# One place and step per group for every kind of piece, in the common list of a fused decoder layer

## The chip, the cores and the metric

The kernel runs on the 8 cores of one Trainium2 chip. Every core holds the whole set of weights and does its own eighth of the tokens; the cores don't talk to each other. The time is the device time of the slowest core, in microseconds (us). The three runs of the kernel before gave 959.8, 961.13 and 963.23 us, a median of 961.13 us.

Engines are named as the profile names them: PE is TensorE (matmul), PEld its weight loads, DVE is VectorE, ACT is ScalarE, POOL is GpSimd, SP is SyncE. SP's queue here only issues transfers; POOL computes and issues transfers too.

## The reference

One layer of a hybrid decoder, on a prompt of 16384 tokens and 128 samples of 8 tokens each, width 1024. Cut to what matters:

```python
h = rmsnorm(x, g_pre_mix)
q, k, v, u = split(h @ w_in)                    # 8 query heads, 2 kv heads, 512 pooling channels
attn = sink_attention(rope(q), rope(k), v)      # causal, window 128, a sink logit per head
pooled = pool_mix(u) @ pool_w * pool_scale      # trailing means over 2, 4, 8, 16, less the token
mix = concat(rmsnorm(attn), rmsnorm(pooled)) @ w_out
x = x + rmsnorm(mix)
x = x + rmsnorm(relu(rmsnorm(x) @ w_up) ** 2 @ w_down)      # 1024 -> 4096 -> 1024
x = x + sigmoid(x @ w_ple_gate + b) * (p @ w_ple)
```

Beside y it returns the new key, value and pooling states of the prompt and of the samples.

## The kernel before, in words

A core has 18 tiles of 128 tokens: one halo tile ahead of its stretch of the prompt, 16 prompt tiles and one tile of samples. They are worked in six groups of three tiles (`GT`): group 0 holds the halo, the first prompt tile and the samples (so its second half has 256 columns, not 384), groups 1 to 5 three prompt tiles each. Activations stay transposed, 128 features on the partitions and up to 384 tokens on the free axis.

The work of a group is cut into *pieces*, named by kind, group and number; "up 1.4" is the fifth up piece of group 1. The first part of a group: `xs` (squares of x, 8 pieces), `xm` and `xr` (sum over the partitions on PE, and 1/rms on ACT), `h` (8), `q` (2), `k`, `u` (4), `v` (products on PE), `qr`, `kr` (rope on DVE), `ue`, `ve` (moves out of PSUM on ACT), `pool` (4, trailing sums on DVE), `pmm` (4) with `pe` (squares and a move), `qk`, `ex`, `mk` (scores on PE, exp on ACT, causal mask on POOL), `pv` with `pd`, `pl`, `pn`, `ps`, `pa` (weighted sums and division by their weight), `cmP`, `cpr`, `cmA`, `car`, `ct` (the two norms of the concatenation), `out` (8) and `oe` (squares), `m2` with `mr` (norm), `m3` (residual add), `m4` (squares), `m5` with `hr` (norm), `m6` (input of the second part). The second part: `up` (32), `re` (relu on ACT, square on DVE), `down` (32 quarter columns), `fe` (8), `dm` with `fr` (norm), `x3` (residual add on DVE and POOL), `xb` (bf16 copy on ACT), `gate` (8) and `tn` (tanh on ACT, products on DVE, add and store of y on POOL).

All pieces stand in one list, `ORDER`. `order()` (lines 119 to 133) gives each piece a number and sorts. Every engine walks the same list and does its own share of every piece that concerns it, so the list sets the program order of each engine, and the engines meet only in semaphores. Each `Signal` (line 143) counts up in the order of the list. An instruction whose wait isn't met holds up everything behind it on its engine. A number in the list is a rank and not a time.

The numbers come from three shared paces: `PACE0` for the first parts of groups 0, 1 and 2 (each shifted and stretched), `PACE` for those of groups 3, 4 and 5, one period of 129 after another, and `TIME` for the second parts, of which groups 1, 2 and 3 have one pattern.

The big weights (out, up, down, gate: 2, 8, 8 and 2 blocks of 1 MB in bf16) pass through a ring of buffers (`NRING` = 3, and two more places early on, in `ff` and in the third x buffer). A block's first use in group 0 or 1 is a *cast*: a transfer that POOL issues, which reads float32 and writes bf16 into a place of the ring; SP then writes the block back to memory (`scr_...`, line 1335) and later uses are fetches of 1 MB by SP (line 1297). Four blocks (`MEM`, the `cm` pieces, line 1230) are cast from memory to memory. A cast or a fetch waits until the place's last block is used up and written back (`block_done`, line 491). A cast's position on POOL is two ring pieces behind the last use of the block before it, in the order of the list; SP takes fetches, write-backs, the loads of x (line 1290; that of group 2 waits for the block up 0.0 to be used up and stands at up 0.5) and the copies of the old sample states (`old`, lines 1329 and 1330) in the order of the list as well. PSUM: three banks for the second part (`mlp_bank`), four for products of the first part, one for the sums (`stat_mm`). Squares go through three buffers `sq` (line 773) to adds on POOL (line 515, `accX`, `accP`, `accB`).

Of the kernel before, what the change touches and what calls it, by code (L numbers as in the profile page):

```python
# [53 lines left out]
def first_part(a, t, f, P, ahead):  # L54

    n, nt = len(steps(a)), len(RT[a])
    o = [(P["tab"] if a else TIME["tab0"], ("tab", a, 0)), (P["xm"], ("xm", a, 0)), (P["xm"] + 1, ("xr", a, 0)),
         (P["m2"], ("m2", a, 0)), (P["m2"] + 1, ("mr", a, 0)), (P["m5"], ("m5", a, 0)), (P["m5"] + 1, ("hr", a, 0)),
         (P["v"], ("v", a, 0)), (P["ve"], ("ve", a, 0)), (P["cmP"], ("cmP", a, 0)), (P["cmP"] + 1, ("cpr", a, 0)),
         (P["cmA"], ("cmA", a, 0)), (P["cmA"] + 1, ("car", a, 0))]  # L60
    for j, (kind, i) in enumerate((("q", 0), ("q", 1), ("k", 0))):
        o += [(P["q"] + P["q_step"] * j, (kind, a, i)), (P["qr"] + P["q_step"] * j, (kind + "r", a, i))]
    for c in range(8):
        o += [(P["xs"] + P["xs_step"] * c, ("xs", a, c)), (P["h"] + 0.65 * c, ("h", a, c)),
              (P["out"] + P["out_step"] * c, ("out", a, c)), (P["oe"] + P["out_step"] * c, ("oe", a, c)),
              (P["m3"] + P["m3_step"] * c, ("m3", a, c)), (P["m4"] + P["m3_step"] * c, ("m4", a, c)),
              (P["m6"] + 0.65 * c, ("m6", a, c))]
    for c in range(4):
        o += [(P["u"] + P["u_step"] * c, ("u", a, c)), (P["ue"] + P["u_step"] * c, ("ue", a, c)),
              (P["pool"] + P["pool_step"] * c, ("pool", a, c)), (P["pmm"] + P["pmm_step"] * c, ("pmm", a, c)),  # L70
              (P["pe"] + P["pmm_step"] * c, ("pe", a, c)), (P["ctP"] + 0.6 * c, ("ct", a, 4 + c)),
              (P["ctA"] + 0.6 * c, ("ct", a, c))]
    for j in range(2 * n):
        q = P["qk"] + P["qk_step"] * j
        o += [(q, ("qk", a, j)), (q + P["ex"], ("ex", a, j)), (q + P["mk"], ("mk", a, j))]
    for i in range(nt):
        for kind in ("pv", "pd", "pl", "pn", "ps", "pa"):
            o.append((P[kind] + P["pv_step"] * i, (kind, a, i)))
# [1426 lines left out]
```

## Time and profile before

| what | value |
|---|---|
| median of 3 runs | 961.13 us (959.8 to 963.23) |
| profiled execution, first to last instruction (span) of the slowest core | 954.2 us (core 4) |
| what the median has beyond that span | 6.9 us |
| spans of the 8 cores | 943.6 to 954.2 us |
| PE busy | 810.5 us, 85% of the span, 5134 matmuls |
| DVE, ACT, POOL busy | 495.0, 404.0, 410.6 us |
| shares of the chain that ended last | PE 55%, DVE 13%, DMA 11%, issue 9%, POOL 7%, ACT 4% |

The page gives the span of the profiled execution and no other time of its own; what lies around the span is taken from the median. Times in the trace count from the span's start. A matmul record's end is modelled, so a busy PE is not PE at its peak; an idle PE is idle.

### The profile page before, as it was taken

To read this page: it belongs to the slowest core of one execution; us is meant where nothing else is said; L and a number is where in the kernel's file an instruction comes from. 1 tells how busy PE (TensorE), PEld (TensorE's weight loads), DVE (VectorE), ACT (ScalarE), POOL (GpSimd) and SP (SyncE) were. 2 spreads that over 40 slices of the span, in tenths; PEclk is the share of its full clock that TensorE was granted. 3 is DMA by queue.
4 is the path that set the end of the run, shared out by engine and by line. 5 is a ranking of instruction groups with operands and counts; after the bars stand their busy time and mean duration, and the time that the engine had idled before them with its cause. 6 is when DMAs were issued, how large, how long until landed. Compare 5 with 4: busy or idle time off the path is not lost.

```text
span 954.2 us, 17287 instructions; the slowest of 8 cores (943.6 to 954.2 us)
## 1 busy us (share of the span) xinstructions
PE 810.5 (85%) x5134; PEld 469.7 (49%) x5134; DVE 495.0 (52%) x883; ACT 404.0 (42%) x846; POOL 410.6 (43%) x464
## 2 busy tenths in 40 slices
PE   0746777968777899989999989999989999999965
PEld 0424434643554656445656445656445666656533
DVE  2767974788144454463756463756463540250062
ACT  3244454436235440645640645640645531341132
POOL 3145643465266320637630637630637421220165
PEclk9957869997998999999999999999999999999988
DMA  8999968998984672336742336752434766666852
GB/s 216 173 208 165 136 176 245 178 222 223 249 247 141 243 240 97 131 132 245 247 175 97 129 136 244 246 173 96 140 134 179 245 204 197 205 199 207 195 199 101
DMA packets 28185, 176.79 MB, mean 185 GB/s; under 512 B 4512, under 2 KB 5792, under 8 KB 9760
## 3 DMA queue, kind: packets, MB, share of 16 engines
q1 hardware_dynamic: 20368, 138.84, 43.4%
q0 software_dynamic: 7296, 35.98, 21.1%
q10 hardware_dynamic: 432, 0.86, 0.4%
q8 instruction: 46, 0.75, 0.3%
q14 instruction: 43, 0.35, 0.1%
HBM read 176.00 MB, written 32.90 MB: 219 GB/s over the span
## 4 chain that ended last, share of the span: by engine, by line
PE 55%; DVE 13%; DMA 11%; issue 9%; POOL 7%; ACT 4%; DVEq 0%; ACTq 0%; POOLq 0%; SPq 0%
PE ps L734 22%; PE ps L719 17%; PE ps L552 4%; DMA xbuf<-xin 3%; DMA ring<-scr_up 3%; PE ps L745 2%; DMA ring<-w_down 2%; PE ps L525 2%; PE ps L560 2%; POOL accX L515 2%; DMA ring<-scr_gate 2%; POOL accP L515 2%; PE ps L699 1%; DVE mixb L1158 1%; DMA ring<-w_up 1%
## 5 line engine op out<-in xcount | busy, mean ns | idle before, releaser
L734 PE MATMUL ps<-h1T,ring 128*128 128x384 bf16 (+1 forms) x1536 | 248.7, 318 | 8.1 <-DMA ring<-w_down 6.0
L719 PE MATMUL ps<-rot,ring 128*128 128x384 bf16 (+1 forms) x1440 | 235.7, 322 | 12.5 <-DMA ring<-scr_up 4.6
L734 PEld LDWEIGHTS ps<-h1T,ring 128*128 128x128 bf16 x1536 | 148.7, 98 | 100.6 <-issue 16.9
L719 PEld LDWEIGHTS ps<-rot,ring 128*128 128x128 bf16 x1440 | 140.1, 98 | 106.2 <-issue 23.6
L1178 DVE TENSOR_TENSOR h1T<-hr 128x384 bf16<-128x384 bf16 (+1 forms) x192 | 103.3, 546 | 134.9 <-ACT hr L913 134.4
L515 POOL TENSOR_TENSOR accB<-accB,sq 128x384 f32<-128x384 f32 (+1 forms) x42 | 43.0, 1023 | 275.9 <-ACT sq L773 275.3
L913 ACT ACTIVATE hr<-ps 128x384 bf16<-128x384 f32 (+1 forms) x192 | 88.3, 468 | 100.5 <-PE ps L719 92.9
L515 POOL TENSOR_TENSOR accP<-accP,sq 128x384 f32<-128x384 f32 (+1 forms) x102 | 104.2, 1022 | 32.5 <-ACT sq L773 28.2
L699 PE MATMUL ps<-catT,ring 128*128 128x384 bf16 (+1 forms) x352 | 63.7, 328 | 16.1 <-DVE catT L1152 8.9
L745 PE MATMUL ps<-rot,ring 128*128 128x384 bf16 (+1 forms) x384 | 68.7, 321 | 4.1 <-DMA ring<-scr_gate 2.4
L1266 POOL TENSOR_TENSOR xbuf<-xbuf,mixb 128x384 f32<-128x384 f32 (+1 forms) x48 | 49.2, 1029 | 43.9 <-DVE mixb L1158 43.9
L1158 DVE SCALAR_TENSOR_TENSOR mixb<-mixb,gcol,RX 128x384 f32<-128x384 f32 (+1 forms) x48 | 42.6, 906 | 36.8 <-ACT RX L765 36.8
L552 PE MATMUL ps<-rot,wi 128*128 128x384 bf16 (+1 forms) x288 | 54.5, 342 | 7.9 <-DVE rot L1041 5.3
L773 ACT ACTIVATE sq<-xbuf 128x384 f32<-128x384 f32 (+1 forms) x84 | 41.7, 509 | 41.7 <-POOL xbuf L1266 24.6
L1189 DVE SCALAR_TENSOR_TENSOR th<-th,ps 128x384 f32<-128x384 f32 (+1 forms) x48 | 25.4, 530 | 63.6 <-ACT th L945 63.6
L699 PEld LDWEIGHTS ps<-catT,ring 128*128 128x128 bf16 x352 | 34.5, 101 | 43.3 <-issue 26.7
L1270 POOL TENSOR_TENSOR ff<-ff,xbuf 128x384 f32<-128x384 f32 (+1 forms) x40 | 42.7, 1083 | 30.0 <-DVE ff L1183 30.0
L773 ACT ACTIVATE sq<-ps 128x384 f32<-128x384 f32 (+1 forms) x102 | 48.4, 475 | 13.6 <-PE ps L677 11.4
L745 PEld LDWEIGHTS ps<-rot,ring 128*128 128x128 bf16 x384 | 37.5, 99 | 31.0 <-issue 10.6
L515 POOL TENSOR_TENSOR accX<-accX,sq 128x384 f32<-128x384 f32 x35 | 35.6, 1017 | 35.5 <-ACT sq L773 30.3
L1276 POOL TENSOR_TENSOR ff<-ff,th 128x384 f32<-128x384 f32 (+1 forms) x40 | 38.3, 960 | 28.2 <-DVE th L1189 27.9
L823 ACT ACTIVATE ubuf<-ps 128x384 f32<-128x384 f32 (+1 forms) x24 | 11.3, 472 | 88.3 <-PE ps L560 83.2
(150 smaller groups left out, 1002.6 us busy)
## 6 DMA issues: line engine op xcount, KB each, us to landing
ring<-scr_dn SPq DMA_DIRECT2D x42, 1024.0 KB, 5.5
ring<-scr_up SPq DMA_DIRECT2D x40, 1024.0 KB, 6.7
ring<-scr_gate SPq DMA_DIRECT2D x12, 1024.0 KB, 5.0
ring<-scr_out SPq DMA_DIRECT2D x9, 1024.0 KB, 5.9
xbuf<-xin SPq DMA_DIRECT2D x5, 1536.0 KB, 8.5
ring<-w_down POOLq DMA_DIRECT2D x6, 1024.0 KB, 14.1
scr_dn<-ring SPq DMA_DIRECT2D x6, 1024.0 KB, 8.0
y<-ff POOLq DMA_DIRECT2D x16, 384.0 KB, 5.0
```

Source lines behind the costliest of these rows:

```text
L515: e.tensor_tensor(out=a[:, 0:n], in0=a[:, 0:n], in1=sq_of(ev)[:, 0:n], op=ALU.add).then_inc(s_acc.sem, 1)
L552: last = e.matmul(ps[:, pair + ab, 0:N - lo], lhsT=wi[:, a + ab, k, :], rhs=rot_of(g, N)[:, k, lo:N], start=(k == 0), stop=(k == 7))
L699: last = e.matmul(ps[:, 3 + i % 4, 0:M], lhsT=buf[:, (i % 4) * 1024 + k * 128:(i % 4) * 1024 + k * 128 + 128], rhs=v8(catT, M)[:, k, :], s ...
L719: last = e.matmul(ps[:, mlp_bank((kind, g, i)), 0:M], lhsT=buf[:, k * 512 + (i % 4) * 128:k * 512 + (i % 4) * 128 + 128], rhs=rot_of(g, M) ...
L734: last = e.matmul(ps[:, bank, 0:M], lhsT=buf[:, k * 128:(k + 1) * 128], rhs=h1T[:, k, 0:M], start=(k == 0), stop=(k == 31))
L745: last = e.matmul(ps[:, mlp_bank(("gate", g, i)), 0:M], lhsT=buf[:, (i % 4) * 1024 + k * 128:(i % 4) * 1024 + k * 128 + 128], rhs=rot_of(g ...
L773: e.activation(out=sq_of(ev)[:, 0:n], in_=src, func=AF.Square).then_inc(s_sq.sem, 1)
L913: e.activation(out=hr[n % 3][:, 0:M], in_=ps[:, mlp_bank(("up", g, i)), 0:M], func=AF.Relu).then_inc(s_relu.sem, 1)
L1158: e.scalar_tensor_tensor(out=v, in0=v, scalar=gcol[:, 24 + i:25 + i], in1=RX[:, 0:M], op0=ALU.mult, op1=ALU.mult).then_inc(s_mx.sem, 1)
L1178: e.tensor_tensor(out=h1T[:, i, 0:M], in0=h, in1=h, op=ALU.mult).then_inc(s_h1.sem, 1)
L1266: e.tensor_tensor(out=v, in0=v, in1=v8(mixb, M)[:, i, :], op=ALU.add).then_inc(s_x2.sem, 1)
L1270: e.tensor_tensor(out=v, in0=v, in1=x_real(g)[:, i, :], op=ALU.add).then_inc(s_x3.sem, 1)
```

## The change

The three paces go. A table `PLAN` holds a start and a step for every kind of piece of every group; six kinds (`SPLIT`) have a pair of their own for each half, quarter or so of their pieces. `order()` takes start + step times the number within the part, and sorts as before. The set of 1698 pieces is the same, no instruction is added or taken away, and the waits are built by the same code from the new list; the counter `s_dn` is filled in the order of the down pieces instead of that of the fe pieces.

```diff
-def first_part(a, t, f, P, ahead):
...
-PACE = {
...
+SPLIT = {"up": 16, "re": 16, "down": 8, "gate": 4, "tn": 4, "ct": 4}
+
+
+def families():
+
+    out = []
+    for g in range(NG):
+        n, nt = 2 * len(steps(g)), len(RT[g])
+        for kind in ("tab", "xm", "xr", "v", "ve", "k", "kr", "cmP", "cpr", "cmA", "car", "m2", "mr", "m5", "hr", "dm", "fr"):
+            out.append((kind, g, 1))
+        out += [("q", g, 2), ("qr", g, 2)]
+        out += [(kind, g, 4) for kind in ("u", "ue", "pool", "pmm", "pe")]
...
+        out += [(kind, g, 32) for kind in ("up", "re", "down")]
+    out += [(kind, 0, 1) for kind in ("esk", "pwp", "wpl", "wpp", "so", "old", "tbs", "tbc")]
+    return out + [("cm", 0, 4)]
+
+
+PLAN = {
+    ("tab", 0, 0): (25.39, 0.0), ("xm", 0, 0): (56.78, 0.0), ("xr", 0, 0): (-193.25, 0.0), ("v", 0, 0): (87.28, 0.0),
...
+    ("old", 0, 0): (2004.85, 0.0), ("tbs", 0, 0): (-21.12, 0.0), ("tbc", 0, 0): (16.3, 0.0),
+    ("cm", 0, 0): (261.14, 0.52), ("tab", 1, 0): (205.59, 0.0), ("xm", 1, 0): (153.24, 0.0),
...
+}
 
 
 def order():
...
+    o = []
+    for kind, g, n in families():
+        part = SPLIT.get(kind, n)
+        for i in range(n):
+            start, step = PLAN[kind, g, i // part]
+            o.append((start + step * (i % part), (kind, g, i)))
     return [p for _, p in sorted(o, key=lambda e: e[0])]
...
-    s_dn = signal("dn", pieces("fe"))
+    s_dn = signal("dn", [(g, i // 4) for g, i in pieces("down") if i % 4 == 3])
```

What the sorted lists give, engine by engine, in the stretches that the prediction speaks of ("a-b" are pieces a to b of the kind and group):

```
PE, first parts of groups 0 and 1
 before  v0 qk0.0-2 pmm0.0 qk0.3 pmm0.1-2 qk0.4 pmm0.3 qk0.5 pv0.0 cmP0 pv0.1 cmA0 out0.0-2 xm1 out0.3-7 q1.0 m2 0 q1.1
 after   v0 qk0.0-5 pmm0.0-3 cmP0 pv0.0-1 xm1 cmA0 out0.0-7 q1.0-1 m2 0
 before  qk1.6 cmP1 qk1.7 pv1.1 up0.0-2 pv1.2 up0.3-8 cmA1 up0.9-10 out1.0 up0.11 out1.1-2 up0.12 ...
 after   qk1.5-6 up0.0 pv1.0 up0.1 qk1.7 up0.2-6 pv1.1 up0.7-11 pv1.2 up0.12-15 cmA1 out1.0-4 xm2 out1.5 q2.0 out1.6-7 ...
PE, group 0's down and group 1's up
 before  up0.30 qk2.0 up0.31 qk2.1-2 m5 1 pmm2.0 qk2.3 pmm2.1-2 qk2.4 pmm2.3 qk2.5 pv2.0 qk2.6 down0.0 ...
 after   v2 m5 1 pmm2.0 down0.0 qk2.0 pmm2.1 down0.1 pmm2.2 down0.2 qk2.1 pmm2.3 down0.3-4 qk2.2 down0.5 qk2.3 ...
 before  down0.23-31 dm0 up1.0-6 m5 2 up1.7-8 gate0.0 up1.9 gate0.1 up1.10-11 gate0.2 ...
 after   down0.24-31 up1.0-3 dm0 up1.4-11 m5 2 up1.12-15 gate0.0-3 up1.16-17 gate0.4 up1.18 gate0.5 ...
PE, one of the three periods (groups 1 and 3; 2 and 4 and 3 and 5 alike, but for single places)
 before  cmA3 dm1 out3.0-6 gate1.0 out3.7 gate1.1-5 up2.0 gate1.6 up2.1 gate1.7 up2.2-3 m2 3 up2.4-23 m5 3 up2.24-25 xm4 up2.26-31 down2.0-5 q4.0
 after   cmA3 dm1 out3.0-7 gate1.0-7 m2 3 up2.0-31 m5 3 down2.0 xm4 down2.1-6 q4.0-1
POOL, first part of group 0 to that of group 2
 before  ... mk0.3 cm0 pe0.3 mk0.4-5 cm1-2 xs1.1-7 cm3 oe0.1-7 m3 0.0 ...     mk1.4-7 CAST up0.3 xs2.1-5 CAST up0.4 xs2.6-7 ...
 after   mk0.0-5 pe0.1-3 xs1.1-7 CAST up0.3 oe0.1-7 cm0-3 m3 0.0-7 m4 0.1-7   mk1.0-7 xs2.1 CAST up0.4 xs2.2-5 CAST up0.5 xs2.6-7 ...
 (m3 and m4 of group 1: before one by one in turn, after m3 1.0-7 with two casts among them, then m4 1.1-7)
POOL, end of group 0's down
 before  ... m3 2.5 m4 2.4 m3 2.6 fe0.7 m4 2.5 m3 2.7 x3 0.0 ...
 after   ... m3 2.4 fe0.7 m4 2.1 m3 2.5 ...
POOL and ACT, one period
 before  POOL x3 1.0-4 oe3.0 x3 1.5 oe3.1 x3 1.6-7 oe3.2-3 tn1.0 oe3.4 tn1.1 ...     ACT xb1.0-2 oe3.0 xb1.3-4 oe3.1 xb1.5 ... mr3 after re2.3
 after   POOL x3 1.0-7 oe3.0-4 tn1.0-1 oe3.5 tn1.2-3 ...                            ACT oe3.0-3 xb1.0-7 oe3.4 tn1.0-1 ... mr3 re2.0-15
SP
 before  write out0.0, write out0.1, fetch out1.0, new sample states, write up0.0, write up0.1, load x2, write up0.2, fetch out1.1, write up0.3 ...
 after   write out0.0, write out0.1, write up0.0, fetch out1.0, write up0.1, load x2, write up0.2, fetch out1.1, write up0.3, new sample states ...
 before  ... old state copies, fetch gate4.0, fetch gate4.1, fetch gate5.0, fetch gate5.1
 after   ... fetch gate4.0, fetch gate4.1, old state copies, fetch gate5.0, fetch gate5.1
```

## Rows read from the trace of the kernel before

**Rows 1.** the page of the profile: its head, and the transfer engines' busy tenths in 40 slices.
```profile
span 954.2 us, 17287 instructions; the slowest of 8 cores (943.6 to 954.2 us)
...
DMA  8999968998984672336742336752434766666852
```

**Rows 2.** stretches: us, length, busy us of PE PEld DVE ACT POOL, PEclk, transfer share, GB/s.
```profile
120.00:134.00 14.00, 9.31 (x37) 2.10 (x35) 11.54 (x18) 8.50 (x15) 8.98 (x12) 0.50 0.62 229
...
504.00:528.00 24.00, 24.00 (x166) 14.96 (x164) 17.72 (x37) 2.48 (x6) 0.00 (x0) 1.00 0.29 108
```

**Rows 3.** timeline of PE in group 0: start us, us, what [idle before <-releaser].
```profile
60.96 0.37 PE L677 MATMUL ps<-rT,pw 128*128 128x256 bf16 x1 [4.44 <-DVE ubuf L1108]
...
75.05 1.19 PE L525 MATMUL ps<-asum,ones_f 128*128 128x256 f32 x2 [4.48 <-DVE asum L1141]
```

**Rows 4.** timeline of POOL, group 0's masks and group 1's x squares.
```profile
67.03 1.08 POOL L1261 TENSOR_SCALAR_AFFINE_SELECT PT<-PT 128x512 bf16<-128x512 bf16 x1
...
82.96 1.06 POOL L515 TENSOR_TENSOR accX<-accX,sq 128x384 f32<-128x384 f32 x1 [0.20 <-POOL accX L515]
```

**Rows 5.** the chain of work that ended last, 0 to 180: start us, us, what.
```profile
86.78 7.17 DVE rot L1041 x8
...
140.93 14.75 DMA xbuf<-xin
```

**Rows 6.** timeline of PE, group 0's up pieces 0 to 2, and 11.
```profile
134.12 3.67 PE L719 MATMUL ps<-rot,ring_x 128*128 128x256 bf16 x24
...
151.65 1.03 PE L719 MATMUL ps<-rot,ring 128*128 128x256 bf16 x8
```

**Rows 7.** a cast's issue on POOL; then issue to landing of write-backs, median us.
```profile
162.93 0.57 POOL L1210 DMA_DIRECT2D ring<-w_up  x1
...
scr_up<-ring SPq DMA_DIRECT2D x5, 1024.0 KB, 18.7
...
scr_up<-ring_x SPq DMA_DIRECT2D x1, 1024.0 KB, 43.1
```

**Rows 8.** waits of PE over the whole span: total us, times, longest.
```profile
PE ps L734 <- DMA ring<-w_down: 6.0, 3, 2.7
...
PE ps L699 <- DMA ring_ff<-scr_out: 2.8, 1, 2.8
...
PE ps L719 <- DMA ring<-w_up: 2.3, 1, 2.3
```

**Rows 9.** timeline of POOL and PE at the end of group 0's down.
```profile
290.77 0.73 POOL L515 TENSOR_TENSOR accB<-accB,sq 128x256 f32<-128x256 f32 x1
...
291.75 1.19 PE L525 MATMUL ps<-accB,ones_f 128*128 128x256 f32 x2 [7.18 <-POOL accB L515]
```

**Rows 10.** waits of PE in one period, 482 to 625.
```profile
PE ps L525 <- POOL accX L515: 1.3, 1, 1.3
...
PE ps L699 <- ACT sq L773: 1.1, 1, 1.1
...
PE ps L699 <- ACT accP L773: 1.0, 1, 1.0
...
PE ps L719 <- ACT hr L913: 0.9, 1, 0.9
```

**Rows 11.** timeline of POOL and PE at group 1's last gate pieces.
```profile
453.34 1.00 POOL L1276 TENSOR_TENSOR ff<-ff,th 128x384 f32<-128x384 f32 x1 [0.78 <-DVE th L1189]
...
455.08 23.56 PE L719 MATMUL ps<-rot,ring 128*128 128x384 bf16 x144
```

**Rows 12.** timeline of the tail: SP's issue of the state copies, PE's first gate of group 4.
```profile
889.70 0.63 SPq L1329 DMA_DIRECT2D kold_s<-sk_raw  x1
...
910.94 2.72 PE L745 MATMUL ps<-rot,ring 128*128 128x384 bf16 x8 [2.38 <-DMA ring<-scr_gate]
```

**Rows 13.** timeline of DVE: the same copy of 128x16, twice.
```profile
202.28 5.17 DVE L1108 COPY ubuf<-ubuf 128x16 f32<-128x16 f32 x1
...
378.18 0.17 DVE L1108 COPY ubuf<-ubuf 128x16 f32<-128x16 f32 x1
```

More of the change, by code:

```diff
@@ L51, in steps @@
     return out
-def first_part(a, t, f, P, ahead):
[L56 to L78, printed above, removed]
-    return [(t + f * u - (ahead if p[0] in ("xs", "xm", "xr", "h") else 0), p) for u, p in o]
@@ L82, in second_part @@
-def second_part(g, up, ustep, dn, dstep, x3, gt, gstep):
-    o = [(x3 - 2.5, ("dm", g, 0)), (x3 - 1.5, ("fr", g, 0))]
-    for m in range(32):
-        o += [(up + ustep * m, ("up", g, m)), (up + ustep * m + 1.7, ("re", g, m)), (dn + dstep * m / 4, ("down", g, m))]
-    for c in range(8):
-        o += [(dn + dstep * (c + 1) + 0.4, ("fe", g, c)), (x3 + 1.1 * c, ("x3", g, c)), (x3 + 1.8 + 1.1 * c, ("xb", g, c)),
-              (gt + gstep * c, ("gate", g, c)), (gt + gstep * c + 1.7, ("tn", g, c))]
-    return o
@@ new lines, in families @@
+def families():
[6 more added lines that the diff above has]
+        out += [(kind, g, 4) for kind in ("u", "ue", "pool", "pmm", "pe")]
+        out += [(kind, g, 8) for kind in ("xs", "h", "ct", "out", "oe", "m3", "m4", "m6", "fe", "x3", "xb", "gate", "tn")]
+        out += [(kind, g, n) for kind in ("qk", "ex", "mk")]
+        out += [(kind, g, nt) for kind in ("pv", "pd", "pl", "pn", "ps", "pa")]
+        out += [(kind, g, 32) for kind in ("up", "re", "down")]
+    out += [(kind, 0, 1) for kind in ("esk", "pwp", "wpl", "wpp", "so", "old", "tbs", "tbc")]
+    return out + [("cm", 0, 4)]
@@ L114 @@
 }
 def order():
-    T = TIME
-    o = first_part(0, 0, 1.0, PACE0, 0) + first_part(1, T["a1"], T["f1"], PACE0, T["p1"]) + first_part(2, T["a2"], T["f2"], PACE0, T["p2"])
-    o += [(T["cm"] + 9 * j, ("cm", 0, j)) for j in range(4)]
-    o += [(T[k], (k, 0, 0)) for k in ("wpl", "wpp", "so", "old", "esk", "pwp", "tbs", "tbc")]
-    o += second_part(0, T["up0"], T["us0"], T["dn0"], T["ds0"], T["x30"], T["gt0"], T["gs0"])
-    for g in range(1, 4):
-        s = T["s1"] + T["period"] * (g - 1)
-        o += second_part(g, s, T["us"], s + T["dn"], T["ds"], s + T["x3"], s + T["gt"], T["gs"])
-        o += first_part(g + 2, s + T["a"], T["f"], PACE, T["p"])
```

49 lines of the change are left out of this document (37 added, 12 removed), and 84 rows, old and new, of tables (PACE, PACE0, PLAN, TIME).

## The prediction

> **What bounds the kernel now.** I read the page first, then the table of stretches, then PE's waits by period, then the chain of waits, and last each engine's timeline around the places where the chain leaves PE. The page gives a span of 954.2 us, 6.9 us less than the median of the runs (961.13); the sum below is made against the span and the 6.9 us are put back. The page's transfer line [rows 1] stands near full over most of the first twelve slices, some 290 us, and at half from there on. In a stretch of the later periods PE is busy for all 24.00 us [rows 2]: there nothing is to be had. Between 120 and 134 us PE works 9.31 of 14 us, at a granted clock of 0.50 (the 1.2 GHz level), and the transfers, at 0.62, don't bound that stretch [rows 2]. So there are two regimes: the first 290 us, where the order of pieces on DVE, POOL and SP makes PE wait, and three equal periods of 143 us with a few waits of about a microsecond each [rows 10]. The sum is over places where the new list moves what is waited for.
>
> **A, groups 0 and 1, to about 100 us.** Score piece qk0.5 stands behind pmm0.3, which waits 4.44 us for the last pooling piece on DVE and runs at 60.96 [rows 3]. Its mask ends at 68.1, the second pv piece follows, and group 1's squares on POOL come behind the masks: the last add ends at 84.0 [rows 4], its norm follows and the h pieces start at 86.78 [rows 5]. In the new list all scores stand ahead of the pmm pieces, the masks ahead of pe's adds, and x's adds behind those. They can start at about 63, behind pmm0.3's move and add; eight places of 1.2 us (1.0 and the 0.2 of idle in the row) end at 73. Next-late are then cmA0, at 75.05 with an idle time of 4.48 us for the division's sums [rows 3], and ct0, done some 3 us behind it, at 78: h could start 8.5 us earlier. But q1 stands behind group 0's 64 out products on PE, some 10 us at the 3.67 us that 24 of this width took [rows 6], so from 78 to 88, and that keeps back part. Bounds: a loss of 1 (xm1 is put ahead of cmA0, one add) and the gain of 8.5. I take 5, nearer the gain, since out0 starts earlier too.
>
> **B, the load of x for group 2.** It is issued at 140.93 and takes 14.75 us on the chain [rows 5]. SP holds it until up0.3 is done. The first three up pieces end at 137.8 [rows 6], then pv1.2 stands before the fourth; one more piece takes 1.2 us (3.67 by three), so without pv1.2 the load goes at 139.0, 1.9 us earlier. The new list also puts up0.0 ahead of two pv pieces. I take 2; at best 4, and at worst what the first rival says, since POOL now has two casts inside x's own adds. The memory casts cm, issued later than before, fall in the stretch at 0.62, where some 5 us of transfer time (14 by 0.38) lay unused [rows 2].
>
> **C, the casts and group 2's first part, 150 to 285.** Piece up0.11 ends at 152.7 [rows 6] and frees its place, but the cast into it is issued at 162.93 [rows 7], because it stands on POOL behind adds that wait for x; in the new list it stands four adds earlier, and up0.3's cast ahead of group 0's oe adds instead of behind group 1's masks. The down pieces now stand among group 2's scores, so their casts' places come free sooner. The waits of PE for these blocks are 6.0 + 2.8 + 2.3 = 11.1 us [rows 8]; a transfer freed earlier in a stretch where the line is nearly full gives back only a part, and I take 4. The upper bound is 11.1. For the lower: one DVE copy of 128x16 took 5.17 us at 202.28 while POOL added, and 0.17 us elsewhere [rows 13]; one more such hit costs 5.
>
> The Trainium skill (page "SBUF — State Buffer", section "SBUF: two separate sides") says that DVE instructions with two SBUF inputs, or in a two-port mode, and POOL instructions share one pair of ports as an exclusive lock, and the later one waits for the other's whole instruction. The trace agrees as far as it goes (5.17 us against 0.17). It speaks against the change, as POOL's fifteen m3 and m4 adds of group 1 now come in one run; its case is the second rival.
>
> **D, the end of group 0.** PE reaches dm0 and waits 7.18 us until 291.75, for an add that POOL did at 290.77, behind seven m3 adds [rows 9]. In the new list four up pieces of group 1 stand ahead of dm0: 4 x 1.31 = 5.2 us of work (23.56 us for 144 matmuls [rows 11], eight to a piece), and the add stands two m3 adds and four m4 adds earlier. The whole wait can go; the first up blocks land a microsecond late. I take 6, bounds 2 (the fetches' own waits come forward) and 7.2. What is late next is gate0, which now has sixteen up pieces ahead of it instead of nine.
>
> **E, the three periods.** Four waits of PE lie at places that move: 1.3 for x's norm, 1.1 + 1.0 for out's squares behind xb copies on ACT, 0.9 for a relu behind a norm, 4.3 us together [rows 10]. In the new list out's squares stand before the xb copies and x's norm behind the first down piece: all four go. But the gate pieces no longer have up pieces among them, and POOL's run of 24 adds (x3, oe, tn) sets their pace: in the old list its last one is at 453.34, and PE had done four up pieces, 5.2 us, by 455.08 [rows 11]. If PE waited for all of that, a period would lose 0.9. But 24 adds of 1.0 us and PE's own out and gate work (18 x 1.31 = 23.6 us) are about level, so I charge half, 2.5, and take 4.3 - 2.5 = 1.8 a period, 5.4 in all; bounds -2.7 and 12.9.
>
> **F, the tail.** SP issues the state copies at 889.70, ahead of the gate blocks, and PE's first gate piece waits 2.38 us for its block until 910.94 [rows 12]. Now both gate4 fetches go first. The stall goes whole, since behind it POOL alternates x3 and tn adds that wait for this gate: 2.4, bounds 0 and 2.4. The copies end long before the span does.
>
> Everything else moves beside a busy PE and is put at nothing: the tables, new state stores and ple's weights hide behind PE's products; uncovered, the largest, the write of the sample states, would hold re0.16 on DVE.
>
> **Sum.** 5 + 2 + 4 + 6 + 5.4 + 2.4 = 24.8 us. The span becomes 929.4, and with 6.9 around it 936.3: I say 936.
>
> **Rivals.** First, POOL's queue decides, and it is slower. In the new list up0.5's cast stands between the adds of x's sixth and seventh square, and waits until up0.3 is written back. SP issues that write about 6 us after the load of x, behind the fetch of out1.1. The seventh add is due 14.75 + 0.5 + 6 x 1.2 = 22.5 us after the load's issue, so a write landing later than 16.5 us holds xm2, q2 and all that follows, one for one. Write-backs took 18.7 us in the middle, and one took 43.1 [rows 7]. At 43.1 the hold is 26.6 us: A and B are eaten, C is gone, D to F give 13.8, so 961.1 + 26.6 - 7 - 13.8 = 967. Against it: the slow one ran beside four cm transfers. Chance 0.13.
>
> Second, port collisions: if each of group 2's four pool copies is held for 5.0 us, as at 202.28 [rows 13], C is -20 instead of 4 and the sum 0.8: 960. Against it: it happened once in the trace. Chance 0.08.
>
> Third, the transfer line alone sets the first 290 us [rows 1], and A to C come to nothing; D to F stay: 13.8 us, 947. For it speaks the line near full; against it the stretch at 0.62 and casts issued 10 us late. Chance 0.23.
>
> Fourth, the early waits were all of order and A to C come at their upper ends, 8.5 + 4 + 11.1, with D to F as above: 37.4 us, 924. Chance 0.18.
>
> The forecast has 0.38.
>
> **How the numbers follow.** The forecast, the third and the fourth are faster by more than 0.3% (2.9 us, about what a measurement of this kernel can tell from no change): 0.79. The second is within it, 0.08; the first is slower, 0.13. The range leaves the first and the second out (0.21) and holds the rest: up to the third with E at its lower bound, 947 + 8 = 955, and a little more, 957; down to all upper bounds, 8.5 + 4 + 11.1 + 7.2 + 12.9 + 2.4 = 46.1, 915, and 5 more for waits not listed, 910.
>
> **What would show it.** In the new trace: h of group 1 starts near 80 (A); x of group 2 is issued near 134 (B); PE's waits for casts sum to some 7 us (C); PE has no wait of several us at dm0 (D); out's products run without the two waits for ACT, and the gates have waits of their own (E); gate4 follows dm5 at once (F). A long idle time of POOL before up0.5's cast shows the first rival. The prediction is wrong if the span between x2's landing and the first up piece of group 1 grows, or if a period stays at 143 us or more.

## The result, and the profile after

The changed kernel takes 949.59 us (median of four runs, 949.12 to 950.60) against 962.18 us of the kernel before in the same comparison: a ratio of 0.9868, with a 95% interval of 0.9842 to 0.9894. The change is worth 12.6 us, half of the 25 that the prediction gave it. The direction was right, the sum was not, and its parts failed by more than the sum shows: one part that stood in it as a gain is a loss. In some executions the cores of one die show a lower granted clock and the time is longer (in the second experiment 1005.4 us at 0.88 to 0.90, against 969.8 at 0.93 to 0.95); the times and ratios below are those of the other executions.

The profiled execution spans 949.1 us (core 2) and took 950.6. So 1.5 us lie around the span here, where the prediction put back 6.9. A second profile of the kernel before (first experiment) has a span of 955.5 us in an execution of 957.06, 1.6 more. So the execution profiled for the prediction took about 956 us by this (an estimate: 954.2 and 1.5), less than any of the timed ones. A difference of the two spans, 5.1 us, is therefore too small a measure of the change. Below, times of places are medians over the eight cores, each read from that core's own trace, unless a row is shown. Line numbers in the rows of the changed kernel are 67 higher than before, in the experiments higher by other amounts; the tiles and shapes tell the operations.

The page of the changed kernel, its head and the transfer engines' tenths (answers to [rows 1]):

```profile
span 949.1 us, 17287 instructions; the slowest of 8 cores (938.7 to 949.1 us)
...
DMA  7999989999678683336653245751545755555672
```

The transfers look as before: near full until about 290 us, half from there on. The table of stretches of the kernel before, two rows, where the new order loses (columns as in [rows 2]):

```profile
85.00:130.00 45.00, 32.84 (x191) 16.71 (x190) 39.79 (x64) 21.25 (x48) 28.41 (x34) 0.80 0.97 165
...
150.00:180.00 30.00, 22.07 (x138) 13.87 (x139) 17.00 (x34) 13.74 (x35) 16.64 (x18) 0.94 0.92 206
```

and of the changed kernel:

```profile
85.00:130.00 45.00, 29.07 (x179) 16.45 (x176) 31.06 (x59) 17.46 (x43) 26.16 (x35) 0.77 1.06 162
...
150.00:180.00 30.00, 18.66 (x96) 9.86 (x95) 18.08 (x37) 15.56 (x36) 14.90 (x17) 0.87 0.98 222
```

PE is busy 3.8 us less in the first stretch and 3.4 us less in the second, and fewer products are done (179 for 191, and 96 for 138). The share of the transfers is higher than before in both. The waits in the timeline of PE of the changed kernel say what is late there (answers to [rows 3, 5, 6]):

```profile
75.63 1.62 PE L592 MATMUL ps<-accX,ones_f 128*128 128x384 f32 x2 [1.67 <-POOL accX L582]
...
107.90 4.27 PE L627 MATMUL ps<-rot,wi 128*128 128x384 bf16 x16 [4.34 <-DVE rt L1125]
...
120.93 1.19 PE L592 MATMUL ps<-accP,ones_f 128*128 128x256 f32 x2 [2.81 <-POOL accP L582]
...
158.94 0.88 PE L592 MATMUL ps<-asum,ones_f 128*128 128x384 f32 x2 [1.84 <-DVE asum L1208]
...
180.79 5.16 PE L619 MATMUL ps<-rot,wi 128*128 128x384 bf16 x13 [0.79 <-DVE rot L1108]
185.74 2.95 PE L766 MATMUL ps<-catT,ring_ff 128*128 128x384 bf16 x16
191.04 0.88 PE L592 MATMUL ps<-accP,ones_f 128*128 128x384 f32 x2 [2.36 <-POOL accP L582]
```

In order: xm1 (8.8 us earlier than in the first profile of before, 84.38); u1.2 waiting for k1's rope on DVE; m5 of group 0; cmA1 (146.53 before); the end of q2.0, which takes its h pieces one by one while out1.6 and out1.7 stand behind it; and m2 of group 1. The timeline of DVE and of SP in the same kernel, for h of group 1, group 0's m3 and the load of x of group 2:

```profile
82.25 4.32 DVE L1108 SCALAR_TENSOR_TENSOR rot<-xbuf,gcol,RX 128x384 bf16<-128x384 f32 x8
...
99.83 6.07 DVE L1225 SCALAR_TENSOR_TENSOR mixb<-mixb,gcol,RX 128x256 f32<-128x256 f32 x8
...
142.13 0.33 SPq L1357 DMA_DIRECT2D xbuf<-xin  x1
```

h of group 1 starts 4.5 us earlier than in [rows 5]; the m3 pieces are one run of 6.07 us ahead of k1's rope; the load of x goes 1.2 us later than in [rows 5]. Of the later places, the timeline of PE at the end of group 0's down, its waits in one period (482 to 625), its longest wait in the period before that (339 to 482), and the tail (answers to [rows 9, 10, 12]):

```profile
301.33 5.36 PE L786 MATMUL ps<-rot,ring 128*128 128x384 bf16 x32
306.53 0.59 PE L592 MATMUL ps<-accB,ones_f 128*128 128x256 f32 x2
...
PE ps L592 <- POOL accB L582: 1.7, 1, 1.7
PE ps L822 <- ACT th L1012: 0.9, 2, 0.7
PE ps L812 <- ACT rot L1002: 0.6, 1, 0.6
PE ps L812 <- DVE th L1256: 0.4, 2, 0.2
...
PE ps L786 <- ACT hr L980: 2.8, 1, 2.8
...
905.81 2.27 PE L812 MATMUL ps<-rot,ring 128*128 128x384 bf16 x8
```

dm0 runs without a wait behind four up pieces, where PE stood 7.18 us. Of the four waits of [rows 10] three are gone and that for a relu has fallen from 0.9 to 0.3; smaller ones for gate's tanh and xb stand in their place, and the wait at dm is 1.7 instead of 1.2. In the period before that one, a wait of 2.8 us for a relu on ACT (at up2.6) is new. gate4.0 follows dm5 at once.

### The profile page after: what moved, and what is told of

Read it like the earlier page. It is cut to its first block, busy times and chain, and to the rows that moved or that the text cites. A ratio compares the mean times of both kernels' runs of the same rounds, so it can differ in the third digit from the quotient of the medians.

```text
span 949.1 us, 17287 instructions; the slowest of 8 cores (938.7 to 949.1 us)
## 1 busy us (share of the span) xinstructions
PE 813.3 (86%) x5134; PEld 472.5 (50%) x5134; DVE 480.1 (51%) x883; ACT 403.8 (43%) x846; POOL 406.1 (43%) x464
## 4 chain that ended last, share of the span: by engine, by line
PE 63%; DVE 11%; issue 9%; DMA 6%; POOL 5%; ACT 5%; DVEq 0%; ACTq 0%; POOLq 0%; SPq 0%
PE ps L801 24%; PE ps L786 20%; PE ps L619 4%; PE ps L766 3%; DMA wi<-w_in 2%; PE ps L592 2%; PE ps L627 2%; DVE mixb L1225 2%; PE ps L680 2%; PE ps L812 2%; POOL ff L1337 1%; DMA xbuf<-xin 1%; PE ps L705 1%; POOL accP L582 1%; DVE sA L1031 1%
## 5 line engine op out<-in xcount | busy, mean ns | idle before, releaser
L801 PE MATMUL ps<-h1T,ring 128*128 128x384 bf16 (+1 forms) x1536 | 252.2, 322 | 5.8 <-DMA ring<-scr_dn 4.0
L1245 DVE TENSOR_TENSOR h1T<-hr 128x384 bf16<-128x384 bf16 (+1 forms) x192 | 91.2, 487 | 113.8 <-ACT hr L980 113.0
L582 POOL TENSOR_TENSOR accP<-accP,sq 128x384 f32<-128x384 f32 (+1 forms) x102 | 100.0, 981 | 73.9 <-ACT sq L840 65.0
L582 POOL TENSOR_TENSOR accB<-accB,sq 128x384 f32<-128x384 f32 (+1 forms) x42 | 40.7, 968 | 208.1 <-ACT sq L840 207.7
L1225 DVE SCALAR_TENSOR_TENSOR mixb<-mixb,gcol,RX 128x384 f32<-128x384 f32 (+1 forms) x48 | 46.3, 1000 | 26.8 <-ACT RX L832 26.8
L766 PEld LDWEIGHTS ps<-catT,ring 128*128 128x128 bf16 x352 | 36.8, 106 | 37.7 <-issue 19.5
L840 ACT ACTIVATE sq<-ps 128x384 f32<-128x384 f32 (+1 forms) x102 | 48.2, 474 | 12.2 <-PE ps L744 10.4
L1231 DVE SCALAR_TENSOR_TENSOR rot<-xbuf,gcol,RA 128x384 bf16<-128x384 f32 (+1 forms) x48 | 30.2, 688 | 44.9 <-ACT RA L832 44.9
L925 ACT ACTIVATE PT<-ps 128x512 bf16<-128x512 f32 (+1 forms) x44 | 35.6, 809 | 36.8 <-PE ps L680 24.2
L619 PEld LDWEIGHTS ps<-rot,wi 128*128 128x128 bf16 x288 | 29.1, 101 | 34.7 <-issue 18.9
```

Of the source, the lines that this page charges most:

```text
L582: e.tensor_tensor(out=a[:, 0:n], in0=a[:, 0:n], in1=sq_of(ev)[:, 0:n], op=ALU.add).then_inc(s_acc.sem, 1)
L619: last = e.matmul(ps[:, pair + ab, 0:N - lo], lhsT=wi[:, a + ab, k, :], rhs=rot_of(g, N)[:, k, lo:N], start=(k == 0), stop=(k == 7))
L766: last = e.matmul(ps[:, 3 + i % 4, 0:M], lhsT=buf[:, (i % 4) * 1024 + k * 128:(i % 4) * 1024 + k * 128 + 128], rhs=v8(catT, M)[:, k, :], s ...
L801: last = e.matmul(ps[:, bank, 0:M], lhsT=buf[:, k * 128:(k + 1) * 128], rhs=h1T[:, k, 0:M], start=(k == 0), stop=(k == 31))
L840: e.activation(out=sq_of(ev)[:, 0:n], in_=src, func=AF.Square).then_inc(s_sq.sem, 1)
L1225: e.scalar_tensor_tensor(out=v, in0=v, scalar=gcol[:, 24 + i:25 + i], in1=RX[:, 0:M], op0=ALU.mult, op1=ALU.mult).then_inc(s_mx.sem, 1)
```

## The experiments

Each kernel takes its order from the two lists, without any other edit. `BEFORE` and `AFTER` are the two lists, `part(P, L)` is the pieces of P in the order of L, and A, B and C are cuts in the old list: ahead of q1.0 (90 us), of the first square of group 2 (150 us) and of m2 of group 2 (285 us). Ratios are to the kernel before in the same call on the same chip, with 95% intervals; the chips differ, and the kernel before took 954.5 to 962.2 us on them.

**The halves.** The first kernel is the old list again, for a second profile.

```diff
-ORDER = AFTER
+ORDER = BEFORE
```

> The kernel before, profiled once more: the old list, nothing else. Theory one (groups 0 to 2 lose in the new list, the later groups gain): the profile has PE at the first down piece of group 1 near 346 us, as the median core of the first profile has it (342 to 352), against 349 of the new kernel, and a period of 143.4 us (down2.0 to down3.0). Rival (the first profile was a lucky execution and the new list loses nothing early): that piece lies at 352 or later on most cores and the first up piece of group 3's first part stands no earlier than in the new kernel.

It took 957.06 us. The first down piece of group 1 comes at 349.9 us (344 to 354 over the cores); the first profile has 347.2 (344 to 352), the changed kernel 350.1. So by 350 us the changed kernel has gained nothing, though one wait of 7 us in front of that place is gone.

```diff
+ORDER = part(BEFORE[:C], AFTER) + part(BEFORE[C:], BEFORE)
```

> The pieces that the old list has ahead of m2 of group 2 (groups 0 and 1, group 2's first part, most of group 0's down) in the order of the new list, everything behind them in the old order. Theory one: parts A to C of the prediction are a loss of 8 to 12 us instead of a gain of 11, so 970 to 974 us. Rival one (the lag of PE's work that the trace shows at 270 us is only work put later, and costs nothing): 960 to 964. Prediction as it stood: 951.

969.75 us, ratio 1.0114 (1.0093 to 1.0136): steps A to C alone are a loss of 10.9 us.

```diff
+ORDER = part(BEFORE[:C], BEFORE) + part(BEFORE[C:], AFTER)
```

> The reverse: the same pieces in the old order, everything from m2 of group 2 on in the new order (parts D, E and F alone). Theory one: the loss of A to C is gone and the gains stay, 949.6 less 8 to 12, so 938 to 942 us. Rival one: the early order costs nothing, 949 to 951. Rival two (the end of group 0's down only gave back what the early part had lost, so D is worth nothing by itself): 962 less three periods of 3.6 less 2.4, so 948 to 950, the same as rival one here; the fourth kernel tells those two apart.

0.9845 (0.9785 to 0.9905), too wide to decide; run three more times below.

```diff
+D1 = set(BEFORE[:BEFORE.index(("down", 1, 0))]) | {("re", 1, 31)}
+ORDER = part(D1, BEFORE) + [p for p in AFTER if p not in D1]
```

> The old order up to the first down piece of group 1, the new order from there on (parts E and F alone). From the two profiles a period (down2.0 to down3.0) is 143.4 us before and 139.7 after: three times 3.7 are 11.1, and 0 to 2.4 for the tail: 962.2 less 11 to 13.5, so 949 to 951 us. If the third kernel is faster than this one by 6 to 9 us, the end of group 0's down (part D) has a gain of its own; if the two are the same, D only gave back the early loss. Prediction as it stood: 5.4 + 2.4, so 954.

952.87 us, ratio 0.9933 (0.9907 to 0.9959): E and F alone are 6.4 us by the ratio, and the time is 2 us above the range that was expected. From the first down piece of group 1 to the end of the last down piece of group 5 PE needs 547.0 us instead of 552.3 (5.3 less), and from there to the end 46.5 instead of 48.4 (means over the cores, 1.9 less). What the third kernel has beyond this one is D. The waits of PE from 270 to 345 us, in this kernel:

```profile
PE ps L674 <- POOL accB L664: 6.4, 1, 6.4
PE ps L883 <- DMA ring<-scr_dn: 3.0, 2, 1.7
PE ps L868 <- DMA ring<-scr_up: 1.2, 1, 1.2
```

and in the third (its profile in the last experiment):

```profile
PE ps L883 <- DMA ring<-scr_dn: 4.4, 2, 2.8
PE ps L904 <- ACT th L1094: 0.8, 1, 0.8
PE ps L894 <- DVE th L1338: 0.6, 1, 0.6
```

Both the wait for dm0's last add and that for the first up fetches are gone; that for down blocks is 1.4 us longer. The stretches behind dm0 differ in one thing more, the granted clock (PEclk, the first number behind the five engines; columns as in [rows 2]). The fourth kernel:

```profile
295.00:300.00 5.00, 2.12 (x6) 1.26 (x7) 0.00 (x0) 1.26 (x3) 4.53 (x6) 0.59 0.15 64
300.00:305.00 5.00, 5.00 (x25) 2.61 (x23) 2.79 (x6) 2.86 (x8) 3.69 (x5) 0.73 0.00 0
```

and the third:

```profile
295.00:300.00 5.00, 5.00 (x32) 3.11 (x31) 4.79 (x5) 2.94 (x8) 5.00 (x5) 1.00 0.66 213
300.00:305.00 5.00, 5.00 (x33) 3.00 (x32) 5.00 (x6) 3.33 (x8) 4.57 (x5) 1.00 0.45 184
```

In the fourth PE stands at dm0 and the clock falls; busy again for all 5.00 us, it does 25 products at 0.73, where the third does 33 at 1.00.

**Where A to C lose.** The next four put one stretch of the changed kernel back, or keep one.

```diff
+ORDER = part(BEFORE[:A], AFTER) + part(BEFORE[A:C], BEFORE) + part(BEFORE[C:], AFTER)   # fifth
+ORDER = part(BEFORE[:A], AFTER) + part(BEFORE[A:B], BEFORE) + part(BEFORE[B:], AFTER)   # sixth
+ORDER = part(BEFORE[:B], AFTER) + part(BEFORE[B:C], BEFORE) + part(BEFORE[C:], AFTER)   # seventh
+ORDER = part(BEFORE[:B], BEFORE) + part(BEFORE[B:], AFTER)                              # eighth
```

> The pieces that the old list has ahead of q1.0 (group 0's first part, x and h of group 1) in the new order, from there to m2 of group 2 the old order, then the new one. Theory one: part A of the prediction was right as far as it goes (PE's work stands 4.3 us ahead at 105 us in the second run's trace) and is lost behind that, in group 1's first part; kept with the old order behind it, it gives 2 to 4 us on top of the third run: 0.975 to 0.980 of before, 935 to 940 us. Rival (h of group 1 comes earlier but x of group 2, whose load waits for up0.3, sets the rest): no faster than the third run, 0.981 to 0.985.

> The new list, but its stretch from q1.0 to the first square of group 2 (group 1's first part: rope, m3 and m4 of group 0, scores, the first up pieces; 90 to 150 us) in the old order. Theory one: the loss has two places, and this one, where DVE does group 0's eight m3 pieces in one run ahead of k1's rope and ACT its squares behind four moves, is worth 5 to 8 of some 11 us: 942 to 945 us, ratio to before 0.981 to 0.984. Rival (one chain: x of group 2 ends last whatever comes ahead, the loss lies behind it): 948 to 950, ratio 0.987 to 0.990.

> The new list, but its stretch from the first square of group 2 to m2 of group 2 (out of group 1 among up pieces, group 2's first part, group 0's down; 150 to 290 us) in the old order. Theory one: in the new order q2.0 stands ahead of out1.6 and out1.7 and no up piece is left to fill PE's wait for h of group 2; this place is worth 4 to 7 us: 943 to 946, ratio 0.982 to 0.986. Rival (the idle time there only follows from what came late ahead of it): 948 to 950, ratio 0.987 to 0.990.

> The old list up to the first square of group 2, the new one from there on. Between the sixth and the third run: against the third it has the new order in 150 to 290 us (loss of that place alone), against the sixth it has part A undone. Theory one: 4 to 7 us above the third run's 0.981, so 0.985 to 0.988, and 2 to 4 us above the sixth. Rival (the second place only follows from the first): as the third run, 0.979 to 0.983.

0.9818 (0.9802 to 0.9834), 0.9866 (0.9832 to 0.9899), 0.9860 (0.9837 to 0.9883) and 0.9850 (0.9836 to 0.9865). The fifth is no faster than the third: its load of x of group 2 was issued at 137.8 and landed at 156.6, after 18.8 us of flight. On this chip the fifth, with both stretches put back, is 2.2 us faster than the sixth and 3.2 us faster than the seventh, with one of them put back each (945.09, 947.27 and 948.26 us). The changed kernel was not run beside them; by its ratio in the result (0.9868) neither the sixth nor the seventh is told from it. That suggests that with one stretch repaired the other still spends most of what was won, but it compares across chips, so it is not shown.

**The transfers.** The third again, the cm casts moved in two kernels and put late in one.

```diff
 # ninth: the third again.  tenth:
+ORDER = cm_behind(AFTER, ("mk", 0, 3), ("mk", 0, 5), ("mk", 0, 5), ("xs", 1, 7))
 # eleventh and twelfth: the fifth, with
+ORDER = cm_behind(ORDER, ("mk", 0, 3), ("mk", 0, 5), ("mk", 0, 5), ("xs", 1, 7))
+ORDER = cm_behind(ORDER, ("xs", 2, 7), ("xs", 2, 7), ("xs", 2, 7), ("xs", 2, 7))
```

> The third run again (old order up to m2 of group 2, new order from there on), in more rounds, since its first ratio had an interval of 0.978 to 0.991. Theory one (the early order costs 8 to 11 us also with the new order behind it): 0.978 to 0.982 of before. Rival (with the new order at the end of group 0's down most of that loss is taken in, and 2 to 4 us are left): 0.983 to 0.986.

> The new list with the four cm pieces alone (casts from memory to memory) back where the old list issues them, among group 0's masks and the adds of x of group 1 (55 to 82 us instead of 95 us). In the traces the load of x of group 2 takes 8.8 us in the new kernel, where it goes just as the last cm lands (142.6 and 143.6 us), and 14 to 15 us in the old one. Theory one (the order of the pieces on PE and DVE loses, not the transfers): that load takes 13 to 15 us, x of group 2 lands at 156 instead of 152, and the time stays within 2 us of the new kernel's: 0.985 to 0.989. Rival (the cm casts fill the transfer line when group 1's first part runs, and make it late): faster by 3 us or more, 0.983 or less.

> The fifth run (new order up to q1.0, old order from there to m2 of group 2, new order behind it) with the four cm casts back at their old places. In the fifth run the load of x of group 2 was issued at 137.8, 2 us earlier than before, but took 18.8 us beside the later cm casts and landed 2.4 us later (156.6). Theory two (the transfers take part A's gain away): it takes 14 to 15 us, lands at 152 to 153, and xm2 comes at 163 to 165 instead of 168: 3 to 4 us faster than the fifth run, ratio 0.977 to 0.980. Rival (x of group 2 is not what is waited for): the fifth run's 0.982 again.

> The same with the four cm casts issued behind the adds of x of group 2's squares (near 160 us). Theory two: the load of x of group 2 goes at 138 and takes 8 to 9 us, as in the new kernel, and lands at 147; xm2 comes near 158 if the squares are what it waits for: 6 to 9 us faster than the fifth run, less what the casts of up and down lose beside 16 MB of later transfers; ratio 0.974 to 0.982. Rival (the line is near full until 290 us whatever the order): the gain is lost again by the first down pieces of group 0 and the ratio is 0.982 or more.

0.9828 (0.9811 to 0.9845), 0.9939 (0.9925 to 0.9952), 0.9843 (0.9820 to 0.9865) and 1.0189 (1.0170 to 1.0208). The tenth took 948.47 us and its trace has the places of the changed kernel (first down piece of group 1 at 350.1 in both); the kernel before took 954.5 us on this chip, so its ratio is higher than that of the changed kernel elsewhere. Whether moving the casts back cost anything can't be told, since the changed kernel was not run here. But on this chip the old early order is 10.7 us faster (937.75 us, the ninth), with the casts at their old places in both: their new place is not what makes the early order slow. Theory one's number for the load of x was wrong, though: it took 8.3 us there, not 13 to 15. The trace has another difference: POOL issues up0.3's cast at 88 us in the changed and in the tenth kernel, and it has landed as the load goes (at 103.9 and, behind the cm casts, at 141.9); in the ninth it goes at 132 us with ple's two loads behind it, and the three land at 144 to 157, around the load. In the eleventh the load took 15.1 us and xm2 came at 164.3, near what was foretold, and still it is no faster than the ninth (xm2 at 163.7): x of group 2 is not what is waited for. The eleventh and the tenth differ in the two stretches of the sixth and seventh, both put back, and are 9.2 us apart (939.28 and 948.47). In the twelfth theory two missed by 35 us (972.99 us). Its row of PE, of POOL's issue of that cast, and of the median from issue to landing:

```profile
220.16 4.10 PE L888 MATMUL ps<-rot,ring 128*128 128x256 bf16 x24 [34.95 <-DMA ring<-w_up]
...
166.49 0.57 POOL L1379 DMA_DIRECT2D ring<-w_up  x1
...
ring<-w_up POOLq DMA_DIRECT2D x5, 1024.0 KB, 53.4
```

The same median in the eleventh:

```profile
ring<-w_up POOLq DMA_DIRECT2D x5, 1024.0 KB, 17.0
```

The cast of up0.5, issued on POOL 1.5 us behind the last cm cast, landed at 219.9 us on this core, after the four (185.3, 195.6, 204.6 and 212.5): PE waited 34.95 us for it. POOL's transfers land in the order of issue (no pair is the other way round in any of the traces), 7 to 10 us apart here.

**Which pieces.** With the old early order as the base, one feature of the new one at a time, all on one chip.

```diff
 # base, thirteenth: the third again (LATE).  fourteenth, in the places that these pieces hold in LATE:
+RUN = [p for p in BEFORE if p[:2] in (("m3", 0), ("m4", 0), ("qr", 1), ("kr", 1), ("ue", 1), ("ve", 1), ("pool", 1))]
+ORDER = places_as(LATE, AFTER, RUN)
 # fifteenth, PE: ... up0.15 q2.0 out1.6-7 m2 1 q2.1 up0.16-19 instead of
 #               out1.6 up0.15 out1.7 up0.16-17 q2.0 up0.18 m2 1 up0.19 q2.1
 # sixteenth, PE: qk1.5-6 up0.0 pv1.0 up0.1 qk1.7 up0.2-6 pv1.1 up0.7-9 pv1.2 cmA1, and re and the divisions to match
```

> The third kernel once more (old order up to m2 of group 2, new behind it), as the base beside which the next three stand on the same chip. 0.981 to 0.985 of before.

> The base with one feature of the new order in group 1's first part: DVE does group 0's eight m3 pieces in one run ahead of k1's rope, and ACT group 0's m4 squares behind the moves of u. In the trace of the second run PE waited 4.35 us for that rope, and m5 of group 0 came 5 us later. Theory A (this run is the loss at 100 to 130 us, and up to 290 us nothing takes it in): 4 to 6 us slower than the base. Rival (x of group 2 comes last anyway, its load waits for up0.3 and the line): within 1.5 us of the base.

> The base with another feature alone: PE takes q2.0 ahead of out1.6 and out1.7, m2 of group 1 and q2.1 right behind them, and the up pieces 0.16 to 0.19 only then. In the second run PE stood some 6 us at q2.0 for h of group 2 with the two out pieces and the up pieces behind it. Theory B (that is the loss at 175 to 195 us): 4 to 7 us slower than the base. Rival (the up pieces used up earlier are the cause, and with up0.15 still ahead of q2.0 the wait is filled): within 2 us of the base.

> The base with a third feature alone: pv1.1 behind up0.6 and pv1.2 behind up0.9 instead of ahead of up0.0 and up0.3, with the divisions behind them, so cmA1 stands behind ten up pieces. In the new list cmA1 came at 159 instead of 145 us. Theory C (the late end of group 1's attention holds out1, and with it xm2 and all of group 2's first part): cmA1 near 155, xm2 6 to 8 us later, 5 to 8 us slower than the base. Rival (the up pieces done ahead are work saved behind, the line sets the rest): within 2 us.

Base 938.57 us, 0.9813 (0.9787 to 0.9840). The run of m3: 945.49, 0.9876 (0.9851 to 0.9901), slower by 6.0 us by the ratio. q2.0 first: 943.96, 0.9866 (0.9838 to 0.9895), slower by 5.1, though the two intervals just touch. pv behind the up pieces: 941.21, 0.9844 (0.9817 to 0.9871), not told from the base (3.0). When PE has done 29% of its columns, counted in its program order, the three stand 3.9, 4.6 and 2.5 us behind the base (354.2, 354.9 and 352.8 us against 350.3). Theory C's cause was there (cmA1 at 152.8 instead of 146.0), its price was not. The timeline of the base at group 1's u pieces and m5 of group 0, at q2.0 and m2 of group 1, and DVE's first m3 pieces:

```profile
106.39 2.76 PE L709 MATMUL ps<-rot,wi 128*128 128x384 bf16 x16 [0.95 <-DVE rt L1207]
...
114.97 0.88 PE L674 MATMUL ps<-accP,ones_f 128*128 128x256 f32 x2 [0.69 <-POOL accP L664]
...
175.67 2.77 PE L701 MATMUL ps<-rot,wi 128*128 128x384 bf16 x16
...
179.14 0.81 PE L674 MATMUL ps<-accP,ones_f 128*128 128x384 f32 x2
...
98.93 1.74 DVE L1307 SCALAR_TENSOR_TENSOR mixb<-mixb,gcol,RX 128x256 f32<-128x256 f32 x3
```

and of the fourteenth:

```profile
113.17 4.70 PE L727 MATMUL ps<-rot,wi 128*128 128x384 bf16 x16 [5.85 <-DVE rt L1225]
...
126.89 1.19 PE L692 MATMUL ps<-accP,ones_f 128*128 128x256 f32 x2 [4.06 <-POOL accP L682]
...
105.10 6.07 DVE L1325 SCALAR_TENSOR_TENSOR mixb<-mixb,gcol,RX 128x256 f32<-128x256 f32 x8
```

DVE does eight m3 pieces in one run before k1's rope, u1.2 waits 5.85 us for that rope instead of 0.95, ACT can move u1.2 and square only behind it, and m5 waits 4.06 instead of 0.69: up0.0 goes at 138.2 instead of 133.6 and the load of x of group 2 at 144.9 instead of 140.4. The edit moves m4, the ropes, u's moves and the pooling of these groups together with m3, so the 6.0 us are theirs together. In the fifteenth, q2.0 has no filler, and m2 of group 1 waits:

```profile
169.82 0.65 PE L721 MATMUL ps<-rot,wi 128*128 128x384 bf16 x3 [0.98 <-ACT sq L942]
...
173.21 4.09 PE L721 MATMUL ps<-rot,wi 128*128 128x384 bf16 x11 [0.30 <-DVE rot L1210]
177.10 3.89 PE L868 MATMUL ps<-catT,ring_ff 128*128 128x384 bf16 x16
183.59 0.88 PE L694 MATMUL ps<-accP,ones_f 128*128 128x384 f32 x2 [2.60 <-POOL accP L684]
```

The base does q2.0's sixteen products in one piece of 2.77 us, at 175.67, with up pieces on both sides. Here q2.0 begins 5.9 us earlier and group 0's first down piece comes 5.5 us later (228.3 instead of 222.8).

**The sizes, on one chip.** The changed kernel and the third kernel.

```diff
 # seventeenth
+ORDER = AFTER
 # eighteenth
+ORDER = part(BEFORE[:C], BEFORE) + part(BEFORE[C:], AFTER)
```

> The changed kernel once more, the new list as it is, on one chip with the next run. If the early order costs behind the new one what it costs behind the old one (11 us), it stands 9 to 12 us above the next run and at 0.988 to 0.995 of before; if the new order at the end of group 0's down takes most of it in, 3 to 6 us above, at 0.985 to 0.988.

> The old order up to m2 of group 2 and the new one behind it, beside the changed kernel on the same chip: 0.980 to 0.984 of before, as in the three runs so far.

948.59 us, 0.9874 (0.9857 to 0.9891), and 943.16 us, 0.9825 (0.9807 to 0.9843). The old early order with the new one behind it beats both kernels, here by 5.4 us over the changed one and 17.2 over the old one (960.32). So with the new order behind it the early order costs 5.4 us on this chip, the second of the two cases foretold.

## Why the prediction was wrong

| step | forecast gain, us | measured gain, us | from |
|---|---|---|---|
| A + B + C | 11 | -10.9 with the old order behind; -5.4 with the new one behind | second run; seventeenth against eighteenth |
| D | 6 | 10.4 (0.9933 to 0.9825, on one chip) | fourth and eighteenth run |
| E | 5.4 | 5.3 | traces of the first and fourth run |
| F | 2.4 | 1.9 | the same |
| all | 24.8 | 12.6 | the result |

**A** foretold h of group 1 near 80 us: it came at 82.25, and when PE has done 5% of its columns, the second kernel is 4.3 us ahead of the first (100.5 against 104.8). So its mechanism is there. But by the eleventh run it is worth nothing: up0.0 comes at 131.1 there and at 131.5 in the ninth, where A is undone. Next-late is group 0's chain m3, m4, m5, hr, m6, which the step didn't follow.

**B** was wrong in sign at the issue (142.6 instead of 139.5; 134 was forecast), since the pieces ahead of up0.3 are later. It was right at the landing for a reason that it did not have: the flight fell from 14.7 to 8.8 us and x landed at 152.2 instead of 154.2. That it lay on the path then fails: xm2 came 10 us later (174.6 against 164.6), behind cmA1 and five out pieces.

**C**: PE's waits for the blocks it named fell from 11.1 us to 3.2 on the profiled core, all of it for an out block. But that is no gain of its own where PE comes later to the blocks.

**The step that failed** is the sentence after F: everything else beside a busy PE, at nothing. The list moved two things that no step priced, and both stood in the list quoted ahead of the prediction: group 0's m3 pieces into one run, near 100 us, and q2.0 with m2 ahead of the up pieces that fill its waits, near 175 us. PE was not busy around either: in the kernel before it works 32.84 us of 45 from 85 to 130 and 22.07 of 30 from 150 to 180, and the prediction's own row has 9.31 of 14 from 120 to 134 [rows 2]. So what was put in PE's way came out as idle time: up to the first down piece of group 1 PE is idle for 109.3 us in the second run and for 100.3 in the first (means over the cores). Alone, with the new order behind, the first costs 6.0 us and the second 5.1 by the ratios; by the places at 29% of PE's columns it is 3.9 and 4.6. pv1 behind the up pieces, which B took for a gain, may add 2.5 to 3.0. These sum to 11.0 us by the places and to 14 by the ratios. The whole early order costs 10.9 us with the old order behind it, and with the new one 5.4 on one chip and 10.7 on another. So the two are large enough to make the loss, but they don't simply add, and that nothing else is in it is not shown.

**D** was right in place and too small. From down0.20 to the first down piece of group 1 PE needs 70.2 us in the eighteenth run and 80.5 in the fourth (means over the cores, as what follows). Of the 10.3 us, 6.4 are idle time: 5.3 at dm0, and the first up fetches stop PE for 2.0 us in the fourth run and 0.2 in the eighteenth, which D left out; other waits, for down blocks and gates, grew a little. The other 3.9 are busy time, 63.7 instead of 67.6 us for the same products. D had no term for that: PE works at a lower clock behind its wait. In the 25 us from dm0 on the granted clock is 0.905 in the fourth run (a mean of the levels 1.2 and 2.4 GHz) and 1.00 in the eighteenth; over the whole stretch it is 0.938 and 0.980, which makes some 3.6 us (an estimate: 0.062 of 80.5 less 0.020 of 70.2). With the new early order the wait at dm0 was longer (8.2 us instead of 5.8 in the second and the first run), and D takes in that as well, 2.4 of the 5.5 us by which A to C cost less there. For the rest, and for the 10.7 us between ninth and tenth run on another chip, the cause stays open: the chip, or the place of the cm casts.

**E** came out to a tenth in its sum, which is in part luck, since its three equal periods did not. From dm1 to dm2 PE needs 143.5 us in the changed kernel and 143.0 in the second profile of before, from dm2 to dm3 139.4 instead of 143.2. So the first period hardly moved (142.6 instead of 143.0 when taken between the first down pieces), and a period that stays at 143 was one of the prediction's own signs of being wrong: the old waits are gone there too, but the new one of 2.8 us at up2.6 stands in their place. Why it stands in that period only was not followed.

**F** was right in its mechanism: gate4.0 follows dm5 at once on every core. But the stall that it took from the profiled core was there on four of the eight cores only, 1.9 to 3.1 us in the first profile and 0.3 to 3.2 in the second; the mean gain of 1.9 us behind the last down piece is not this stall alone.

**The rivals.** The first (POOL held at a cast) didn't happen: up0.3 was written back in 12.9 us (median, 15.9 at most), and nothing is held below 16.5. The third named 947, nearest of all to 949.6, and for the wrong reason: A to C are not nothing but a loss, which the larger D nearly made up for. Nor did the transfers alone set the first 290 us, since x of group 2 landed earlier and nothing followed from it, and the fourteenth and fifteenth run got slower by the order of pieces on PE, DVE and ACT. The fourth (A to C at their upper ends) is refuted by the second run. The second placed its collisions at the four pool copies of group 2; these took 0.79, 0.17, 0.18 and 0.18 us. They came elsewhere: the timeline of DVE and of POOL in the changed kernel, group 1's m3 pieces.

```profile
197.50 0.61 DVE L1225 SCALAR_TENSOR_TENSOR mixb<-mixb,gcol,RX 128x384 f32<-128x384 f32 x1
...
202.95 1.43 DVE L1225 SCALAR_TENSOR_TENSOR mixb<-mixb,gcol,RX 128x384 f32<-128x384 f32 x1
...
202.97 0.99 POOL L1333 TENSOR_TENSOR xbuf<-xbuf,mixb 128x384 f32<-128x384 f32 x1 [0.57 <-DVE mixb L1225]
```

Five of the eight took 1.36 to 2.58 us, the other three 0.61, as all eight on the profiled core in the first profile of before. In a run, each piece's add on POOL falls on the next piece on DVE: 5.2 us more of DVE for eight pieces, alike on all eight cores (10.0 to 10.1 us in all, against 4.9 on seven of the eight in the second profile of before). Whether PE lost by it is not shown. That fits the lock that the prediction cited from the Trainium skill (page "SBUF — State Buffer", section "SBUF: two separate sides"): in these rows both start within 0.02 us and the DVE piece ends 0.42 us behind POOL's add, though its own record starts first.

## What to carry to other kernels

A piece moved in a common list moves on every engine that has a share in it: price the moved pieces' own work as well as the waits they free, and write "hidden" only where the row of that stretch shows the hiding engine busy. Filler (here the up pieces) should stand around the pieces that take their inputs one by one, not ahead of them. When two stretches in a row are slow, repair both before a verdict: either alone was not told from nothing here (0.9866 and 0.9860 against 0.9868, across chips), and both together gave 9.2 us on one chip. A list may be taken in parts, since its later part was worth 17 us on its own. And price a wait of several us with the slower clock behind it: at dm0 that was 3.9 us on top of 6.4.
